# Two fused transformer blocks in fp32: first weight slot in halves, norms turned by a diagonal product, biases reordered, unread passes on TensorE

## What was changed

The first block of the weight stream comes in two halves, each with its own semaphore, and is split in halves (`first_hi`, `first_lo`); the first projection waits for each half by itself. In the four norms ahead of a projection VectorE no longer scales the token rows: it scales the 128x128 identity by the reciprocal root, and TensorE multiplies the unscaled tokens by this diagonal, an fp32 product in place of a transpose. The biases, gains and additions of the norms stand in another order in VectorE's program, and norm 5 takes its squares in the order in which the sums end. The table of the square root is loaded before the squares of norms 3 and 6. The result is scaled in part by ScalarE. Ahead of each turning TensorE runs 18, 27, 27 and 8 passes whose result nobody reads.

```diff
--- before.py
+++ after.py
@@ -240,8 +240,10 @@
         for h in range(2):
             sp.dma_start(X[:, h, :], xt[:, h, :]).then_inc(S(f"x_loaded{h}"), 16)
         sp.dma_start(C[:, 0:CLEVEL], consts[:, 0:CLEVEL]).then_inc(S("consts_loaded"), 16)
+        sp.dma_start(raw[:, 0, 0:PW // 2], stream[0, :, 0:PW // 2]).then_inc(S("first_arrived"), 16)
         sp.dma_start(PC[:, :], cols).then_inc(S("cols_loaded"), 16)
-        for p in range(RING):
+        sp.dma_start(raw[:, 0, PW // 2:], stream[0, :, PW // 2:]).then_inc(arrived[0], 16)
+        for p in range(1, RING):
             load(p, p)
         sp.dma_start(C[:, CLEVEL:], consts[:, CLEVEL:]).then_inc(S("tables_loaded"), 16)
         sp.dma_start(P[:, MASKS, 0:128], masks).then_inc(S("masks_loaded"), 16)
@@ -256,8 +258,8 @@
         for p in range(RING * (1 + whole), NPAIRS):
             sp.wait_ge(lo_ready, p - RING + 1)
             load(p, p % RING)
-        for n, (h, c) in enumerate(CHUNKS):
-            sp.wait_ge(S("result_ready"), n + 1)
+        for h, c in CHUNKS:
+            sp.wait_ge(S(f"result_ready{h}{c}"), 1)
             sp.dma_start(out[:, h, c * 512:c * 512 + 512], scaled(h, c)).then_inc(S("result_stored"), 16)
         sp.wait_ge(S("result_stored"), 64)
 
@@ -280,6 +282,19 @@
             dve.wait_ge(pair_done, p - (RING - 1))
         dve.tensor_tensor(wlo[:, slot, :], raw[:, slot, :], whi[:, slot, :].bitcast(F32), ALU.subtract).then_inc(lo_ready, 1)
 
+    def first_hi(act):
+
+        act.wait_ge(S("first_arrived"), 16)
+        act.activation(whi[:, 0, 0:PW // 2], raw[:, 0, 0:PW // 2], ACT.Copy).then_inc(S("first_hi_ready"), 1)
+        act.wait_ge(arrived[0], 16)
+        act.activation(whi[:, 0, PW // 2:], raw[:, 0, PW // 2:], ACT.Copy).then_inc(hi_ready, 1)
+
+    def first_lo(dve):
+
+        for ready, done, at in ((S("first_hi_ready"), S("first_lo_ready"), slice(0, PW // 2)), (hi_ready, lo_ready, slice(PW // 2, PW))):
+            dve.wait_ge(ready, 1)
+            dve.tensor_tensor(wlo[:, 0, at], raw[:, 0, at], whi[:, 0, at].bitcast(F32), ALU.subtract).then_inc(done, 1)
+
     def three_passes(pe, dst, lhs, rhs, first, last, **kw):
 
         for n, (a, b) in enumerate(((lhs[0], rhs[0]), (lhs[0], rhs[1]), (lhs[1], rhs[0]))):
@@ -293,6 +308,8 @@
             for k in range(KT):
                 if k % 2 == 0:
                     pe.wait_ge(S(need), 4 * rewrite + k // 2 + 1)
+                if rewrite == 0 and need == "x_hi" and k % 4 == 0:
+                    pe.wait_ge(lo_ready if k else S("first_lo_ready"), 1)
                 for half in range(2):
                     at = k * 256 + half * 128
                     for w, x in passes:
@@ -304,7 +321,8 @@
 
     def pair_matmuls(pe, p, slot, form, rewrite=None):
 
-        pe.wait_ge(lo_ready, p + 1)
+        if rewrite != 0:
+            pe.wait_ge(lo_ready, p + 1)
         if rewrite is not None:
             first_pair(pe, slot, rewrite)
             return
@@ -561,9 +579,11 @@
         at = 88 + 10 * (n % 3) + i
         return SC[:, at:at + 1]
 
-    def norm_act(act, n, use=None, loaded=False, updated=None):
-
-        order = CHUNKS if use is None else (ORDER_OUT if use in (0, 2) else ORDER_DOWN)
+    def norm_act(act, n, use=None, loaded=False, updated=None, order=None):
+
+        order = order or (CHUNKS if use is None else (ORDER_OUT if use in (0, 2) else ORDER_DOWN))
+        if n in (3, 6):
+            load_sqrt(act)
         for i, (h, c) in enumerate(order):
             if use is not None:
                 wait_acc(act, use, i)
@@ -575,8 +595,6 @@
                 act.wait_ge(S("norm_partial"), 4 * n + i - 1)
             act.activation(P[:, SQ + 2 * (i % 2):SQ + 2 + 2 * (i % 2), :].rearrange("p a t -> p (a t)"), acc(h, c) if use is not None else chunk(h, c),
                            ACT.Square, accum_out=stat(n, 2 * h + c)).then_inc(S("norm_partial"), 1)
-            if i == 0 and use in (1, 3):
-                load_sqrt(act)
             if c == 1:
                 act.wait_ge(S("norm_partial"), 4 * n + i + 1)
                 act.wait_ge(S("norm_bias"), 2 * n + h + 1)
@@ -593,36 +611,77 @@
         dve.wait_ge(S("norm_rms"), 2 * n + h + 1)
         link(dve, dve.reciprocal(stat(n, 8 + h), stat(n, 6 + h)))
 
+    def post_gain(dve, n, use, h, c):
+
+        dve.wait_ge(S("norm_partial"), 4 * n + (ORDER_OUT if use in (0, 2) else ORDER_DOWN).index((h, c)) + 1)
+        gain = words(POST_GAIN[n], 0, D)[:, c * 512:c * 512 + 512]
+        return mark(dve, dve.tensor_tensor(scaled(h, c), acc(h, c), gain, ALU.mult))
+
+    def post_add(dve, n, h, gained):
+
+        for c in range(2):
+            settled(dve, gained[c])
+            dve.scalar_tensor_tensor(chunk(h, c), scaled(h, c), stat(n, 8 + h), chunk(h, c), ALU.mult, ALU.add)\
+               .then_inc(S("x_updated"), 1)
+
     def post_dve(dve, n, use):
 
-        gain = words(POST_GAIN[n], 0, D)
         dve.wait_ge(S("gain_loaded"), 16 * (n // 2 + 1))
-        written = {}
-        for i, (h, c) in enumerate(ORDER_OUT if use in (0, 2) else ORDER_DOWN):
-            dve.wait_ge(S("norm_partial"), 4 * n + i + 1)
-            written[h, c] = mark(dve, dve.tensor_tensor(scaled(h, c), acc(h, c), gain[:, c * 512:c * 512 + 512], ALU.mult))
-            if c == 0:
-                norm_bias(dve, n, h, i)
-                continue
-            norm_scale(dve, n, h)
-            settled(dve, written[h, 1])
-            for k in range(2):
-                dve.scalar_tensor_tensor(chunk(h, k), scaled(h, k), stat(n, 8 + h), chunk(h, k), ALU.mult, ALU.add)\
-                   .then_inc(S("x_updated"), 1)
-
-    def add_dve(dve, use):
-
-        for i, (h, c) in enumerate(CHUNKS):
-            wait_acc(dve, use, (ORDER_OUT if use in (0, 2) else ORDER_DOWN).index((h, c)))
-            dve.tensor_tensor(chunk(h, c), chunk(h, c), acc(h, c), ALU.add).then_inc(S("x_updated"), 1)
+        if use == 0:
+            first = [post_gain(dve, n, use, 0, 0)]
+            norm_bias(dve, n, 0, 0)
+            second = [post_gain(dve, n, use, 1, 0)]
+            norm_bias(dve, n, 1, 1)
+            first.append(post_gain(dve, n, use, 0, 1))
+            norm_scale(dve, n, 0)
+            post_add(dve, n, 0, first)
+            second.append(post_gain(dve, n, use, 1, 1))
+        else:
+            first = [post_gain(dve, n, use, 0, 0)]
+            norm_bias(dve, n, 0, 0)
+            first.append(post_gain(dve, n, use, 0, 1))
+            norm_scale(dve, n, 0)
+            post_add(dve, n, 0, first)
+            norm_bias(dve, n, 1, 2)
+            second = [post_gain(dve, n, use, 1, 0), post_gain(dve, n, use, 1, 1)]
+        norm_scale(dve, n, 1)
+        post_add(dve, n, 1, second)
+
+    def add_dve(dve, use, h, c):
+
+        wait_acc(dve, use, (ORDER_OUT if use in (0, 2) else ORDER_DOWN).index((h, c)))
+        dve.tensor_tensor(chunk(h, c), chunk(h, c), acc(h, c), ALU.add).then_inc(S("x_updated"), 1)
+
+    def diagonal_scale(dve, n, h):
+
+        norm_scale(dve, n, h)
+        dve.tensor_scalar(scale_of(h), ident, stat(n, 8 + h), None, ALU.mult).then_inc(S("x_scaled"), 1)
 
     def scale_dve(dve, n):
 
         for h in range(2):
             norm_bias(dve, n, h, 2 * h)
-            norm_scale(dve, n, h)
-            for c in range(2):
-                dve.tensor_scalar(scaled(h, c), chunk(h, c), stat(n, 8 + h), None, ALU.mult).then_inc(S("x_scaled"), 1)
+            diagonal_scale(dve, n, h)
+
+    def last_gain(dve, h, c):
+
+        dve.wait_ge(S("x_updated"), 12 + 2 * h + c + 1)
+        dve.tensor_tensor(scaled(h, c), chunk(h, c), words(POST_GAIN[6], c * 512, 512), ALU.mult).then_inc(S("last_gained"), 1)
+
+    def last_scale_dve(dve, h, c):
+
+        dve.wait_ge(S("last_gained"), 2 * h + c + 1)
+        dve.tensor_scalar(scaled(h, c), scaled(h, c), stat(6, 8 + h), None, ALU.mult).then_inc(S(f"result_ready{h}{c}"), 1)
+
+    def last_scale_act(act, h, c):
+
+        act.wait_ge(S("last_gained"), 2 * h + c + 1)
+        act.wait_ge(S("last_scales"), h + 1)
+        act.activation(scaled(h, c), scaled(h, c), ACT.Copy, scale=stat(6, 8 + h)).then_inc(S(f"result_ready{h}{c}"), 1)
+
+    def scale_of(h):
+
+        return P[:, 44, h * 128:h * 128 + 128]
 
     def turn_lo(dve, n, gain):
 
@@ -642,13 +701,24 @@
 
         return bank(1 + j // 2)[:, (j % 2) * 256:(j % 2) * 256 + 256]
 
+    def idle_passes(pe, tile, width, n):
+
+        for _ in range(n):
+            pe.matmul(bank(0)[:, 0:width], tile[:, 0:128], tile[:, 0:width], start=True, stop=True)
+
+    IDLE_PASSES = {0: (RF, 384, 18), 1: (CR, 256, 27), 2: (CR, 256, 27), 3: (CR, 256, 8)}
+
     def turn_pe(pe, r):
 
+        if r == 0:
+            pe.wait_ge(S("scalars_set"), 5)
+        elif r == 1:
+            pe.wait_ge(S("masks_rounded"), 2)
+        idle_passes(pe, *IDLE_PASSES[r])
         for h in range(2):
+            pe.wait_ge(S("x_scaled"), 2 * r + h + 1)
             for j in range(KT):
-                if j % 4 == 0:
```

(51 more changed lines are left out.)

## What the kernel has to compute

```python
def rmsnorm(x, w):
    y = x * lax.rsqrt(jnp.mean(x * x, axis=-1, keepdims=True) + EPS)
    return y * w

# first block
h = rmsnorm(x, norm_mix_pre);  proj = h @ w_in          # gated linear attention, pooling, block attention
x = x + rmsnorm(mixed @ w_out, norm_mix_post)
h = rmsnorm(x, norm_ffn_pre)
x = x + rmsnorm((silu(h @ w_gate) * (h @ w_up)) @ w_down, norm_ffn_post)
# second block
h = rmsnorm(x, norm1_g);       proj = h @ w_in_2        # hgrn2, mlstm, ssd
x = x + mixed @ w_out_2
u = causal_dwconv(rmsnorm(x, norm2_g) @ w_up_2)
x = x + (silu(u_g) * u_v) @ w_down_2
return rmsnorm(x, final_g)
```

## Where the time went without the edit

| | |
|---|---|
| median of 3 runs | 1191.17 us (1190.58 to 1191.62) |
| profiled execution, its own time | 1190.71 us |
| its span in the profile | 1188.9 us |
| TensorE busy (PE) | 1107.2 us, 93% |
| VectorE busy (DVE) | 757.5 us, 64% |
| ScalarE busy (ACT) | 605.8 us, 51% |
| mean granted TensorE clock | 0.978 |
| DMA | 184.39 MB, mean 155 GB/s |

### Its profile

How to read it: one execution, slowest core, us unless ns; L and a number is a source line. 1 busy time by engine, 2 the same in 40 slices (tenths; PEclk the granted TensorE clock), 3 DMA queues, 4 the chain that set the end, 5 groups by cost and what they waited for, 6 DMA issues and landing times. The chain is left out here.

```text
span 1188.9 us, 22504 instructions
## 1 busy us (share of the span) xinstructions
PE 1107.2 (93%) x9384; PEld 1048.4 (88%) x9384; DVE 757.5 (64%) x988; ACT 605.8 (51%) x784; POOL 0.2 (0%) x4
## 2 busy tenths in 40 slices
PE   6999999998999998979988899989998998999997
PEld 5988998978999997878987899989997998999996
DVE  7255667667555556687787444765555767767775
ACT  6454546436344336567554535546454546555454
POOL 0000000000000000000000000000000000000000
PEclk9999999999999998989999999999999999999999
DMA  7433434454455552443333133352443444455440
GB/s 289 170 107 108 178 137 150 176 204 160 178 182 198 185 178 105 145 175 113 136 140 111 72 134 127 131 177 107 149 171 142 165 179 170 178 193 187 185 177 36
DMA packets 26967, 184.39 MB, mean 155 GB/s; under 512 B 3064, under 2 KB 3592, under 8 KB 5128
## 3 DMA queue, kind: packets, MB, share of 16 engines
q1 hardware_dynamic: 26312, 181.38, 42.2%
q10 hardware_dynamic: 576, 1.85, 0.5%
HBM read 182.17 MB, written 1.05 MB: 154 GB/s over the span
## 5 line engine op out<-in xcount | busy, mean ns | idle before, releaser
L281 DVE TENSOR_TENSOR wlo<-raw,whi 128x2048 fp32r<-128x2048 f32 x170 | 388.8, 2291 | 240.8 <-ACT whi L274 235.9
L286 PE MATMUL pp<-XH,whi 128*128 128x256 f32 x1696 | 487.7, 288 | 19.2 <-DVE HF L986 12.4
L286 PE MATMUL pp<-XL,whi 128*128 128x256 f32 x1696 | 482.9, 285 | 0.0
L286 PE MATMUL pp<-XH,wlo 128*128 128x256 f32 x1696 | 482.7, 285 | 0.0
L274 ACT ACTIVATE whi<-raw 128x2048 fp32r<-128x2048 f32 x170 | 323.8, 1910 | 66.2 <-PE pp L286 48.4
L286 PEld LDWEIGHTS pp<-XH,whi 128*128 128x128 f32 x1696 | 328.4, 194 | 25.5 <-DVE HF L986 13.1
L286 PEld LDWEIGHTS pp<-XL,whi 128*128 128x128 f32 x1696 | 328.6, 194 | 0.8
L286 PEld LDWEIGHTS pp<-XH,wlo 128*128 128x128 f32 x1696 | 328.3, 194 | 0.0
L286 PE MATMUL pp<-Y,whi 128*128 128x256 f32 x480 | 87.2, 283 | 0.4 <-DVE HF L419 0.2
L1591 ACT ACTIVATE Y<-P 128x256 fp32r<-128x256 f32 x44 | 18.5, 419 | 132.7 <-DVE P L1624 132.7
L286 PEld LDWEIGHTS pp<-Y,whi 128*128 128x128 f32 x480 | 75.1, 192 | 0.9 <-DVE HF L419 0.4
(11 more groups left out here) (298 smaller groups left out, 1283.0 us busy)
## 6 DMA issues: line engine op xcount, KB each, us to landing
raw<-stream SPq DMA_DIRECT2D x170, 1024.0 KB, 4.8
P<-gains ACTq DMA_DIRECT2D x3, 512.0 KB, 3.3
X<-xt SPq DMA_DIRECT2D x2, 512.0 KB, 4.7
out<-P SPq DMA_DIRECT2D x4, 256.0 KB, 2.0
C<-consts SPq DMA_DIRECT2D x1, 345.5 KB, 11.7
P<-rows_w ACTq DMA_DIRECT2D x1, 272.0 KB, 2.7
U<-poolw SPq DMA_DIRECT2D x1, 256.0 KB, 10.5
PC<-cols SPq DMA_DIRECT2D x1, 177.0 KB, 5.5
```

Source lines behind the costliest of these rows:

```text
L281: dve.tensor_tensor(wlo[:, slot, :], raw[:, slot, :], whi[:, slot, :].bitcast(F32), ALU.subtract).then_inc(lo_ready, 1)
L286: done = pe.matmul(dst, a, b, start=first and n == 0, stop=last and n == 2, **kw)
```

## A guess before measuring

TensorE, busy 93% of the span, was taken as the bound, with gains where it waits or behind its end: 2.2 + 0.5 + 2.0 + 0 + 3.0 = 7.7 us, hence 1183.5 us, between 1181.0 and 1187.5.

## Measured

Change in run time: -0.30%.

| | before | changed |
|---|---|---|
| median | 1190.99 us (22 runs, 1188.15 to 1192.84) | 1186.35 us (22 runs, 1184.83 to 1190.53) |
| ratio to before | | 0.9970, 95% interval 0.9961 to 0.9979 |
| profiled execution, its own time | 1190.71 us | 1184.83 us |
| its span | 1188.9 us | 1182.8 us |
| TensorE busy | 1107.2 us, 93% | 1119.1 us, 95% |

The change makes the kernel faster by 0.30%: the ratio is that of the mean times, which differ by 3.6 us. The medians differ by 4.6 us, as the times of the changed kernel fall into two groups: thirteen runs from 1184.83 to 1186.53 us with a mean clock of 0.984 or 0.985, and nine from 1187.82 to 1190.53 us with 0.977 to 0.980. The forecast was 7.7 us; 1186.35 lies in its range, but the gain by the mean times is less than half of the one forecast.

What follows compares the result with a forecast made beforehand.

Steps and rivals of the forecast that it cites:

- The start: First projection, begun at 14.34 us before, would begin near 12 through halves, earlier bias and smaller scaling: gain 2.2 us.
- Turning 1: Turning near 271 us: chain 0.3 us shorter, eaten by the product; first projection pair loses 0.5 us less to clock: gain 0.5.
- Turning 2: Turning at 468.22 us before: starts about 1 us earlier, projection's upper phase saves 1 us more at full clock: gain 2.0.
- Turning 3: Turning already at full clock: the earlier bias is paid back by the dearer product, 0 us, or 0.2 lost.
- The diagonal as a whole: At each turning fp32 products, two instructions each, replace transposes: 16 products take about 3.6 us at full clock.
- The tail: Kernel's end: table load of 1.28 us and late bias leave the chain, two engines scale the result: gain 3.0 us.
- The way to the other side: Unread passes do not hold the clock; each of four turnings takes 3.7 us more, about 1198 us; slower given 0.04.

## Afterwards

### Why the prediction was right in direction and wrong in size

The kernel became 3.6 us faster by the mean times (ratio 0.9970; 4.6 us by the medians), not 7.7. By the profiles the sum is 2.4 us at the tail, 1.5 at turning 2, 0.3 at turning 3, nothing at turning 1 and a loss of 0.5 at the start. The main cause of the measured gain is the shorter tail, 2.4 of 3.7 us, then turning 2, where 0.9 us came from the clock that the unread passes held. The main cause of the shortfall is the start, 2.7 of 4.0 us.

**The start, forecast +2.2 us, measured -0.5: the failed step.** The forecast let ScalarE start on XH, the upper part of the turned tokens, near 11.1 us and the projection near 12, with the turning at the full clock, as if the 18 unread passes filled a wait and cost nothing. In the program they stand behind TensorE's wait for the identity. They began at 6.30 us and took 4.82 us on a TensorE that had run nothing before; the diagonals were ready at 7.35 and 8.90, and the turning began at 10.96, 1.9 us later than before. XH began at 13.45 and the projection at 14.45, no sooner than the 14.34 before. The second weight block started at 20.67 us instead of 20.19. The loss of 0.5 us by itself is smaller than what this start differs by between two profiles of the same start (20.67 and 21.81 us); that the passes hold it up does not hang on it. With the same passes issued before that wait, at 1.84 us, the turning began at 7.42, XH at 11.35, the projection at 12.22 and the second block at 18.54, and the kernel took 1183.06 us. So the halves of the weight block, the earlier bias and the full clock were read rightly, and were together worth 1.6 us against before, once the passes were out of the way. With no start passes at all the products ran at half pace, 6.76 us for 32, and the kernel still took 1185.77 us.

**Turning 1, forecast +0.5, measured 0.0.** The forecast was a shorter chain, paid back by the dearer product, and 0.5 us less lost to the clock. The clock was held: it was granted 1.00 from 271.50 to 275.20, and the 32 instructions took 3.84 us. But the clock had cost the projection little: from its first product to that of the second block it took 6.15 us instead of 6.27. What ended the stage is another chain: turned columns, XH on ScalarE, upper part of the next weight block on ScalarE, lower part on VectorE. TensorE waits 0.16 us for that lower part at 281.21, where before it had arrived just as TensorE finished (281.03). With transposes in place of the products, XH starts 0.3 us earlier and the stage takes 13.44 us instead of 13.75: the passes gave 0.3 us and the diagonal took it back.

**Turning 2, forecast +2.0, measured +1.5.** The mechanism was right: behind 5.11 us of idle time the clock had been 0.50, and with the passes it was 1.00. The turning began 1.1 us sooner, as forecast (1.0). The upper phase of the projection took 3.9 us instead of 4.8 (470.97 to 474.89 us, before 471.64 to 476.47), nearly the 1.0 us forecast. The terms left out were two: the dearer turning, 0.2 us, and the wait for the lower part of the next weight block, with which the rest of the first block took 0.3 us longer. The passes alone, put into the kernel before, gave 0.9 us; the earlier table load and the reordered norms gave 0.9 more; the diagonal took 0.3. Without the passes the changed kernel needs 15.43 us here, no less than the 15.29 before.

**Turning 3, forecast 0, measured +0.3.** The forecast let the dearer product pay back the earlier bias. The reordered norms gave 0.9 us, and the product with the diagonal cost 0.7 of it, so it did not take all.

**The diagonal as a whole.** The forecast priced its 16 products at 3.6 us; they take 3.84. What it did not weigh is that a shorter scaling (0.29 us instead of 0.88) does not pay where the second half of the turning queues behind the doubled instructions of the first. With the transposes kept the kernel took 1183.92 us instead of 1186.35, and turnings 1 to 3 took 0.3, 0.3 and 0.7 us less. The Trainium skill, "Perfetto Trace Analysis", section on optimizing tensor performance, advises to use a transpose for a transpose and not an ordinary product; this case agrees, at 1.09 us for 8 transposes against about 1.9 us for 8 products (half of 3.84).

**The tail, forecast +3.0, measured +2.4.** The forecast took the table load of 1.28 us and the late bias out of the chain, let two engines scale the result, and took the whole gain of the last write for a gain of the kernel. The mechanism was right: load and bias left the chain, and the last writes to the result moved from 6.2 us behind the start of the last addition to 3.0 us behind it. But ScalarE scales its two pieces only behind both norms, so three of the four stores are issued in one row from 1179.04 on. The last issue ends at 1180.37, 0.7 us behind the last write instead of 0.4, and the span ends 2.4 us behind that issue instead of 2.0: together 3.2 us behind the last write instead of 2.4. With the old tail put back the stage took 8.6 us again and the kernel 1188.07 us; at mean clocks of 0.984 and 0.985 its runs took 1187.56 to 1188.36 us against 1184.83 to 1186.53.

**The way to the other side.** The forecast's strongest rival, that the passes would not hold the clock at all (1198 us), did not come about at turnings 1 to 3; at the start the passes themselves stood in the way, which the forecast had at no cost.

The profiled spans differ by 6.1 us, more than the 3.7 us of the stages. The rest, 2.4 us, arose where both kernels run the same instructions and the granted clock was 0.97 instead of 0.95. No run shows that the change earned it: executions of the changed kernel spread from 1184.83 to 1190.53 us, with mean clocks from 0.985 down to 0.977. Nor is it shown that it did not: no listed run of the kernel before had a mean clock above 0.982, and the passes at the turnings raise that mean themselves (0.978 to 0.983 in the kernel before with the passes added, 0.974 to 0.979 in the changed kernel without any).

Left open: how the gain at turning 2 from the order divides between the earlier table load and the order of the norms was not tried, nor were early passes and transposes together, nor the halves of the first weight block by themselves. Which part of the new tail gives how much is not shown either, as it was put back only as a whole.

### What to carry to other kernels

Work that only keeps TensorE busy must end before the real work is ready: place it ahead of the wait it is meant to fill, not behind it, and count it at the slow pace if TensorE has run nothing before. Before an operation is moved to TensorE to shorten another engine's step, follow when its first consumer gets its first tile, since a doubled instruction count ahead of that tile can cost more than the step saves. Where a small difference is looked for and the granted clock wanders, compare stage by stage from a fixed event, not by spans.

### What the runs showed of the hardware

- At the very start the listed clock and the pace disagree: without start passes the products from 7.29 to 14.05 us ran 0.21 us apart, half the later pace of 0.12, while the window of that run from 7.30 to 11.20 lists a granted clock of 1.00. In the kernel before, the 16 transposes from 9.07 us took 3.65 us, as long as those at 0.50 later, and the window from 9.10 to 12.70 lists 1.00 too. What slows the start is therefore not shown by the clock's records.

```profile
7.30:11.20 3.90, 3.90 (x18) 1.00 1.01 399
```

- How long the 18 start passes take differs from run to run of the same instructions: 4.82, 4.89, 5.47 and 6.05 us in four profiles. The start of the kernel before wanders too: with the first projection starting at 14.34 and 14.24, its second block started at 20.19 and 21.41.
- Without the passes TensorE was idle for 4.1 us ahead of turnings 1 and 2, and the granted clock was 0.50 from 272.20 to 275.00; behind passes and 1.9 us of idle time, in the kernel before with the passes added, it was 1.00 at turning 2. The Trainium skill, "TensorE: Matmul & The Clock Gate", section on the PE-mode transpose, says that the full clock does not engage for transposes. Here, behind the passes, 8 transposes took 1.09 us at turning 2 with a granted clock of 1.00, and in the kernel before 16 took 3.68 us at 0.50, so the full clock held for them and their pace followed it; the measurement decides. The window with the 16 transposes behind the passes:

```profile
469.02:471.60 2.58, 2.11 (x16) 1.00 0.00 0
```
